# Modulation blocks on more ring slots, and the first input block contracted in two halves

## The diff under test

The first four mod blocks are renumbered: mods 0 and 1 are shift and scale of features 0 to 511, mods 2 and 3 those of features 512 to 1023. The order at the start is now: mods 0 and 1, the tokens turned (ACT modulates chunks 0 to 3 on the way), the first input block contracted over chunks 0 to 3 (`half_contract`), mods 2 and 3, DVE scales chunks 4 to 7, then the other half of the block.

The slots are dealt anew. Mods 11 to 15 have 1, 0, 2, 1, 0 and `even_w_out` comes behind them; mods 16 to 23 have 0, 0, 1, 0, 1, 0, 1, 0. In layer 1 the mods stand behind other groups, and 22 and 23 stand in attention too; `assign(1)`, SP's load of mod 23 inside `pairs(1)` and POOL's gate rows between the first gathers go.

```
-MOD_EARLY = 3
+MOD_EARLY = 2
...
-             {0: ((), (16,)), 1: ((), (17,)), 2: ((), (18,)), 3: ((), (19,)), 4: ((), (20,)), 5: ((), (21,)), 7: ((20, 21), ())})
+             {0: ((), (16,)), 2: ((), (17,)), 4: ((), (18,)), 5: ((), (19,)), 6: ((), (20,)), 7: ((), (21,)),
+              8: ((), (22,)), 9: ((), (23,))})
...
-        for n in range(MOD_FIRST):
-            mod_block(n, (2, 0, 1, 2)[n])
...
+        mod_block(0, 2)
+        mod_block(1, 1)
         big_block(0)
+        mod_block(2, 2)
+        mod_block(3, 1)
         big_block(1)
...
         for m in range(mod_behind(nwin), 16):
-            mod_block(m)
+            mod_block(m, (1, 0, 2, 1, 0)[m - mod_behind(nwin)])
+        for n in range(2):
+            add_block(("wout", 0, n), rows(I["even_w_out"][0], DC)[:, :, n * 512:n * 512 + 512], (DC, 512), 2 - n)
...
+        for m in range(16, MODS):
+            if m == 22:
+                add_block(("wout", 1, 0), rows(I["mla_w_o"][0], DC)[:, :, 0:512], (DC, 512), 2)
+            mod_block(m, (0, 0, 1, 0, 1, 0, 1, 0)[m - 16])
+        add_block(("wout", 1, 1), rows(I["mla_w_o"][0], DC)[:, :, 512:1024], (DC, 512), 1)
...
                 for i in range(PAIRS):
-                    if i == SETS - 1 and layer == 1:
-                        load(blockno[("mod", 23)])
...
+            for h in range(GH):
+                half_contract(("qff", first - 2, h), 0)
             for m in range(MOD_EARLY, MOD_FIRST):
                 modulation(m)
...
-            for c in range(DC):
+            for c in range(4, DC):
                 for g, ts in enumerate((slice(0, P), slice(P, TOK))):
```

More of the change, by code:

```diff
@@ L486, in mod_block @@
         def mod_block(n, slot=2):
-            b = n % 12
-            add_block(("mod", n), I["mod_w"][n // 12].rearrange("(p c) n -> p c n", c=DC)[:, :, b * 512:b * 512 + 512], (DC, 512), slot)
+            add_block(("mod", n), I["mod_w"][n // 12].rearrange("(p c) n -> p c n", c=DC)[:, :, columns_of(n)], (DC, 512), slot)
         WIN = [(0, 512), (512, 768), (768, 1280), (1280, 1792), (1792, 2304), (2304, 2816), (2816, 3328)]
-        for n in range(MOD_FIRST):
-            mod_block(n, (2, 0, 1, 2)[n])
         win = rows(I["even_w_in"][0], DC)
-        wout = [rows(I[name][0], DC) for name in ("even_w_out", "mla_w_o")]
         nwin = len(WIN_ORDER)
         def big_block(n):
[L499 to L504, removed]
+            lo, hi = WIN[WIN_ORDER[n]]
+            add_block(("win", WIN_ORDER[n]), win[:, :, lo:hi], (DC, hi - lo), n % 2)
+        mod_block(0, 2)
+        mod_block(1, 1)
         big_block(0)
+        mod_block(2, 2)
+        mod_block(3, 1)
         big_block(1)
@@ L677, in _ @@
             every_expert(0)
-            for n in range(first1 + RING, blockno[("mod", 23)]):
+            for n in range(first1 + RING, len(blocks)):
                 load(n)
@@ L756, in pairs @@
                         scatter(i)
[L758 removed]
+            weights_arrived(pool, ("mod", MOD_FIRST - 1))
             for d, nm in enumerate(("hgrn_lb_fwd", "hgrn_lb_bwd")):
@@ L834, in contract, with half_contract @@
                     last = nc.tensor.matmul(out, lhs(c), rhs(c), start=(c == 0), stop=(c == chunks - 1))
+                return last
+            def half_contract(key, k):
+                n = number[key]
+                out = bank(key) if k == 0 else banks[n % BANKS]
+                w = block_view(("win", WIN_ORDER[0]))
+                h = key[2]
+                for c in range(4 * k, 4 * k + 4):
+                    last = nc.tensor.matmul(out[:, 0:TOK], w[:, c, h * P:(h + 1) * P], hT[:, c, :], start=(c == 0), stop=(c == DC - 1))
                 return last
@@ L984, in queries_keys @@
                         used(("qT1", g, 1), ("uq", 0))
+                    if g == 2:
+                        used(("qT1", g, 1), ("uq", 1))
                     if g == 3:
-                        for block in (("ukv",), ("uq", 1)):
-                            used(("qT1", g, 3), block)
+                        used(("qT1", g, 3), ("ukv",))
                 def scores(n):
@@ L1266, in _ @@
                 transposed("hT", 0, t)
+            first = WIN_ORDER[0]
+            weights_arrived(pe, ("win", first))
+            for t in range(NT):
+                emptied_now(pe, ("hT", 0, t, 0))
+            for h in range(GH):
+                half_contract(("qff", first - 2, h), 0)
             for m in range(MOD_EARLY, MOD_FIRST):
@@ L1389, in norm @@
                 done(nc.scalar.activation(small[:, 8 + t:9 + t], small[:, 4 + t:5 + t], ACT.Exp, scale=-0.5))
-            def to_features(kind, layer, t):
-                b = filled(act, (kind, layer, t, 0))
-                emptied_by_me(nc.scalar.activation(hT[:, 0:4, t * P:(t + 1) * P],
-                                                   b[:, :].rearrange("p (c n) -> p c n", c=4), ACT.Copy))
             def modulated(kind, layer, t):
                 which, g = (1 if kind == "h2T" else 0), (0 if t == 0 else 1)
-                act.wait_ge(modc_ready, 2 * layer + which + 1)
+                if kind == "hT" and layer == 0:
+                    act.wait_ge(modc_half, 1)
+                else:
+                    act.wait_ge(modc_ready, 2 * layer + which + 1)
                 b = filled(act, (kind, layer, t, 0))
```

79 lines of the change are left out of this document (41 added, 38 removed).

## The program it belongs to

```
mod = silu(c) @ mod_w[l] + mod_b[l]                  # (1024) @ (1024, 6144), for c_ctx and for c
h   = rms_norm(x) * norm_w * (1 + scale1) + shift1   # adaLN in front of the mixer
x   = x + gate1 * mixer(h)                           # layer 0: first h @ even_w_in (1024, 3328)
h2  = rms_norm(x) * norm_w * (1 + scale2) + shift2
x   = x + gate2 * moe(h2)                            # routing, then 16 pairs of experts
y   = rms_norm(x) * final_w                          # after layer 1
```

## Where the time went without the edit

| | |
|---|---|
| median of three runs | 1171.72 us |
| the profiled execution | 1175.2 us, span 1173.3 us |
| PE busy | 969.1 us, 83% of the span |
| DVE, ACT busy | 437.7 us, 242.1 us |
| mean granted TensorE clock | 0.921 |
| HBM read | 312.95 MB |

### Its profile

The page is one execution under the profiler, slowest core; times in us unless marked ns, Lnnn a source line. Parts: engine busy times, 40 slices in busy tenths (PEclk is TensorE's granted clock), DMA queues, the critical chain, the costliest instruction groups (busy, mean ns, idle before and its releaser), DMA issues.

```text
span 1173.3 us, 15187 instructions
## 1 busy us (share of the span) xinstructions
PE 969.1 (83%) x6262; PEld 513.9 (44%) x6262; DVE 437.7 (37%) x943; ACT 242.1 (21%) x525; POOL 107.4 (9%) x131
## 2 busy tenths in 40 slices
PE   4799989776894799978886998879896699988785
PEld 3555554455544333323333645556455233333242
DVE  1446544763425223222226225326235123322135
ACT  2144332332112111000003024324221101000012
POOL 0400000110000111111100200000000211111100
PEclk9899989888997799999898999979896799999897
DMA  9736453654456499999995352545544999999992
GB/s 356 241 144 246 150 186 144 260 208 145 190 239 269 158 416 424 425 425 425 425 396 200 77 194 72 179 146 216 240 190 165 356 417 424 424 425 426 425 400 92
DMA packets 84744, 320.83 MB, mean 273 GB/s; under 512 B 10155, under 2 KB 13755, under 8 KB 60864
## 3 DMA queue, kind: packets, MB, share of 16 engines
q1 hardware_dynamic: 69200, 288.86, 61.8%
q0 software_dynamic: 13696, 26.14, 6.5%
q10 hardware_dynamic: 1776, 4.81, 1.0%
HBM read 312.95 MB, written 26.53 MB: 289 GB/s over the span
## 4 chain that ended last, share of the span: by engine, by line
PE 58%; DMA 23%; DVE 8%; SPq 5%; ACT 3%; issue 2%; ACTq 0%; DVEq 0%; PEldq 0%; POOLq 0%
PE bank L834 27%; DMA ARENA<-in_moe_w_up 15%; PE bank L1179 11%; DMA ARENA<-in_mod_w 7%; PE bank L1209 5%; PE bank L874 4%; SPq L626 3%; SPq L629 2%; PE bank L1166 2%; PE bank L1072 1%; DMA ARENA<-h_dram,ARENA 1%; PE bank L1044 1%; PE bank L1011 1%; PE bank L1189 1%; DVE X L2008 1%
## 5 line engine op out<-in xcount | busy, mean ns | idle before, releaser
L1179 PE MATMUL bank<-ARENA 128*64 128x512 f32 x960 | 228.2, 631 | 38.2 <-DMA ARENA<-in_moe_w_up 36.6
L834 PE MATMUL bank<-ARENA,hT 128*128 128x512 f32 (+3 forms) x480 | 191.3, 558 | 6.9 <-DVEq L2089 3.7
L1179 PEld LDWEIGHTS bank<-ARENA 128*64 128x64 f32 x960 | 76.9, 145 | 186.1 <-issue 183.8
L834 PEld LDWEIGHTS bank<-ARENA,hT 128*128 128x128 f32 x480 | 93.0, 196 | 97.9 <-issue 85.1
L1209 PE MATMUL bank<-ARENA 128*64 128x512 f32 x512 | 116.9, 598 | 15.1 <-ACT ARENA L1515 15.1
L1956 DVE TENSOR_TENSOR ARENA<-bank,ARENA 128x256 f32<-128x256 f32 x32 | 13.6, 425 | 237.1 <-ACT ARENA L1505 237.1
L874 PE MATMUL bank<-ARENA,cond 128*32 128x128 f32 x1536 | 62.8, 332 | 46.4 <-DMA ARENA<-in_mod_w 45.5
L1505 ACT ACTIVATE ARENA<-bank 128x256 f32<-128x256 f32 x32 | 12.3, 384 | 373.7 <-PE bank L1179 351.6
L736 POOL DMA_INDIRECT ARENA<-h_dram,ARENA x32 | 35.9, 1122 | 508.8 <-DVE ARENA L1945 289.4
L874 PEld LDWEIGHTS bank<-ARENA,cond 128*32 128x32 f32 x1536 | 53.1, 134 | 53.9 <-DMA ARENA<-in_mod_w 36.0
L1971 DVE SCALAR_TENSOR_TENSOR GATE<-bank,ARENA,GATE 128x512 f32<-128x512 f32 x60 | 42.3, 746 | 84.5 <-PE bank L1209 84.5
(11 more groups left out here) (314 smaller groups left out, 1001.0 us busy)
## 6 DMA issues: line engine op xcount, KB each, us to landing
ARENA<-in_moe_w_down SPq DMA_DIRECT2D x32, 2048.0 KB, 31.3
ARENA<-in_moe_w_gate SPq DMA_DIRECT2D x30, 2048.0 KB, 26.7
ARENA<-in_moe_w_up SPq DMA_DIRECT2D x30, 2048.0 KB, 31.5
ARENA<-in_mod_w SPq DMA_DIRECT2D x24, 2048.0 KB, 9.9
ARENA<-in_even_w_in SPq DMA_DIRECT2D x6, 2048.0 KB, 8.5
y_dram<-ARENA POOLq DMA_DIRECT2D x2, 3072.0 KB, 12.4
ARENA<-y_dram SPq DMA_DIRECT2D x6, 1024.0 KB, 17.3
GATE<-mod_dram POOLq DMA_DIRECT2D x8, 512.0 KB, 4.9
```

The costliest lines, as they stand in the source:

```text
L834: last = nc.tensor.matmul(out, lhs(c), rhs(c), start=(c == 0), stop=(c == chunks - 1))
L1179: last = nc.tensor.matmul(banks[2 + i % 2][64 * e:64 * e + 64, :], XGT[:, c, 64 * e:64 * e + 64], w[:, e, :, c, :], start=(c == 0), stop=( ...
```

## A guess before measuring

Chain of waits: 15% expert up weights (untouched), 7% modulation weights, the other large shares PE's own work. Terms 17.8 + 17.5 + 5.0 + 1.0 + 0 = 41.3 off 1175.2 give 1133.9; less 3.5, median 1130, range 1119 to 1148.

## Timing with the edit

The kernel now needs 3.5% less time.

The changed kernel takes **1131.64 us** (median of 4 runs, 1127.28 to 1134.18) against 1172.41 for the kernel before (4 runs, 1167.86 to 1176.76): a ratio of 0.9649, 95% interval 0.9599 to 0.9699. The forecast was 1130, in a range of 1119 to 1148. The profiled execution took 1134.18 us, with a span of 1132.4.

A forecast was written before the change was run, and what follows sets the result against it.

The forecast's parts named there:

- Layer 0's attention, -17.8: Mods 11 to 15: 20.6 us of load waits and slow clock go, softmax waits come; bounds -20.6 and -9.
- the 2.8 us of softmax waits: Layer 0's attention: PE waits about 2.8 us in all for shares, copies and exponentials once the load waits go.
- Rival A: Both attentions: the softmax on DVE and ACT holds PE for half the loads' time; +16, 1146 us, chance 0.15.
- Layer 1's attention, -17.5: 19.1 us of waits and slow clock go, mods 22 and 23 add 4.5, 3.1 comes back; bounds -22 and -8.
- mod 22 lands within a microsecond of PE's asking: Layer 1's attention: by 10.14 us a load and about 5 per block in front, landing about 796, use 797.
- rival B: Layer 1: one or two blocks land late behind others in the queue, waits 4 to 5 us; +9, 1139, chance 0.20.
- the prediction's own signs of being right: Among them: PE's mod-weight waits under 2 us in both attentions, layer 1's gap to first gathered tokens 5 to 6 us.
- Routing, -5.0: Layer 1: earlier pair 2 cuts the gap by 5.15 us, mods leaving 0.2, cold slot matmuls +1.3, 0.9 gained before.
- Experts, -1.0: Layer 1's experts: if late pair 2 causes 205.0 against layer 0's 202.2 us, 2.8 go; bounds 0 and -2.8.
- The start, 0: First input block in two halves ends between 62.4 and 64.4 us, before 63.63; bounds +1.5 and -3.3.
- Rival C: The expert stream sets the end regardless, so the change doesn't reach it; 1172 us, chance 0.03.
- D: Bias waits chain the loads, so PE waits for each of the 11 late mods; slower, 1188 us, chance 0.03.

The follow-up runs named there:

- wout_last: The changed kernel with both halves of `mla_w_o` behind mod 23 in the queue of loads; 1125.29 us, ratio 0.9609, on another chip than most runs.
- halves_interleaved: The changed kernel with mods 2 and 3 on PE between heads 0-1 and 2-3 of the first input block's first half; 1130.49 us, ratio 0.9643.
- pair2_late: The changed kernel with the 6 MB of pair 2 of layer 1's experts held until the slot matmuls are done; 1133.47 us, ratio 0.9688.
- start_only: The kernel before with only the new start (first input block in two halves, mods 2 and 3 between); 1169.65 us, ratio 0.9987.
- tables_later: The changed kernel with GpSimd's loads of the small tables held until mod 4 has arrived; 1130.63 us, ratio 0.9631.
- interleaved_tables_later: The changed kernel with the edits of halves_interleaved and tables_later together; 1124.78 us, ratio 0.9588, on another chip than most runs.
- l1_slots_only: The kernel before with only layer 1's slots, mods 22 and 23 in attention, pair 2 not behind mod 23; 1151.31 us, ratio 0.9842.

## Afterwards

### Why the prediction was right, step by step

The mechanism was right: the loads go out earlier, PE's waits for them in both attentions go, but for one, and the routing's gap before the first tokens shrinks by half. The sum was right as well, 41.3 us where the profiled executions differ by 41.0 (1175.2 to 1134.18), but that it came so near is in part luck: two of its terms were off by 2.3 and 3.5 us in opposite directions, and one had no cause.

**Layer 0's attention, -17.8.** From mod 10 to the last transposes the kernel before needs 292.33 - 214.62 = 77.7 us, after 272.33 - 214.69 = 57.6: 20.1 less. The 20.6 of waits and slow clock went as read from the earlier trace rows; 0.84 of them, the last transposes' own, fall behind this stretch, and 0.7 us that no term had were gained ahead of mod 11. The term that was mis-sized is the 2.8 us of softmax waits in their place: the largest such wait is 0.21 us. Rival A, which made it larger still, falls. One reading was too general: after waits of 3.8 us or more not every mod runs in 3.64 us. One mod of the kernel before takes 2.58 after 4.12, and mod 14 has the row below; the sum had both at their own lengths.

```profile
276.54 3.27 PE L874 MATMUL bank<-ARENA,cond 128*32 128x128 f32 x64 [4.10 <-DMA ARENA<-in_mod_w]
```

**Layer 1's attention, -17.5.** From mod 16 to the projection after takes 796.77 - 701.23 = 95.5 us against 832.02 - 722.46 = 109.6 before: 14.0 less. The step that failed is "mod 22 lands within a microsecond of PE's asking". The length of the load was right (10.14 and about 5 for the block in front; measured 15.06), in part by luck: a lone load takes 8.6 to 8.9 us in this stage of the kernel before, and mod 22 had two blocks in front. What was wrong is the time between issue and use: a landing at 796 against a use at 797 leaves, with those 15 us, some 16 from the issue to PE's asking, and there were 12.3 (764.39 to 776.67). So PE stood 2.83 us for the landing, with a mod of 3.15 instead of 1.95 behind it: 4.0. Another 1.6 went to the results at 734.27 and the mod behind them, which ran on a slow clock in that execution (2.83 and 2.23 us; 1.53 and 1.95 in wout_last). So rival B came true in small, and one of the prediction's own signs of being right, waits for mod weights under 2 us in both attentions, was met in layer 0 alone. (Its rows also add up to 19.1 - 4.5 + 3.1 = 17.7, not 17.5.) wout_last, without the wait, has 789.20 - 699.38 = 89.8, 19.7 less than before: my count was too small by some 2 us here as in layer 0, and the late block took more than that back.

On the queue the Trainium skill's page "DMA: Bandwidth & Descriptors", "Queues, rings and completion order", which the prediction drew on for rival B, says that each engine takes up its ring in order. The runs agree: the block behind the half took 15.06 and 15.20 us to land, whichever mod it was, and in none of the twelve traces does a block of weights in SP's queue land before one issued ahead of it. That a block can't overtake another is the prediction's own conclusion; the section lets a later descriptor finish its write before an earlier one. The same section of the Trainium skill says that each engine takes turns between the queue rows that have work for it, packet by packet. The 22.0 us of mod 4 beside GpSimd's tables in halves_interleaved are in keeping with that; no run shows the turns themselves.

**Routing, -5.0.** From the projection to the first gathered tokens: 85.3 before, 80.8 after, 4.5 less. The pieces came as read: the gap fell by 5.08 (forecast 5.15), the cold slot matmuls took 1.27 back (1.3), and what stands ahead of them gave 0.7 (0.2 and 0.9). pair2_late gives 4.3 us of p0 to p3 back by one load.

**Experts, -1.0.** Measured 0.6, but the term had no cause. It rested on layer 0 taking 202.2 us and layer 1 205.0. In the eleven other executions layer 0 takes 203.7 to 206.1, layer 1 204.2 to 205.4, whether pair 2 is early or late: 202.2 was one execution's chance. Nor does the read-back mark the end of the layer's work: in that execution PE's first row behind the experts starts 22.1 us after it (621.92), in start_only 17.6 (618.55 against 600.98), so it was the read-back that came early, not the experts that were faster.

**The start, 0.** The end is as forecast, as far as a column that varies by 3 to 4 us can tell (mod 10 at 214.69 against 214.62; start_only is the same as before within 0.4%). The way isn't quite. I counted an idle stretch of about 3 us ahead of each half: ahead of the second it came, 3.15 us, and that half ran cold in 12.28; ahead of the first PE stood 1.01 us, and it ran warm in 10.56, where I had 12.5. The block ended at 62.85, 0.8 earlier than before, and most of that went to mod 4, for which PE waited 0.67 us.

**The frame.** The prediction took 3.5 us off because the profiled execution lay above the median. The table supports it: p3 to m16, which no kernel here changes, is 324.8 in the execution of before and 321.0 to 323.3 in the others. The profiled execution of after lies above its median too, by 2.5.

Rival C falls, as the first load of layer 1's experts came 35 us earlier (832.20 to 796.95), and so does D, as layer 0's attention has no wait for a mod block. What remains open is why the first half ran warm in some executions and cold in tables_later and pair2_late (12.25 us in both).

### What to carry to other kernels

Read a late load from both ends: when it was issued and what stands in front of it in its queue; moving the block in front by one place only hands the wait to the next one, until everything urgent is ahead of everything that isn't. An edit that gives nothing by itself may be the half of one that does: where two waits end one just behind the other, take both away in one kernel before either is given up. And compare two stages of one execution only after other executions have shown how far such a stage varies, and that the event at which you cut ends the stage.

### What the runs showed that was not expected

- Small loads from another queue can make a big one take half as long again and more: mod 4's 2 MB, behind the 2 MB of the second input block each time, took 22.0 us beside GpSimd's tables (halves_interleaved; 1.17 of the engines' time, 173 GB/s) and at most 13.7 in tables_later and interleaved_tables_later, where they came after it (407 to 409 GB/s with the tables held back).
- The length of a wait doesn't tell how slow PE is after it. The same mod takes 3.64 us after 3.80 and after 6.40, 3.44 after 3.45, 3.15 after 2.83 and 3.61 after 2.75 (l1_slots_only), but 2.58 after 4.12 and 1.95 after 2.31. At the start, the first half-heads kept the full clock after 2.47 us of idle in halves_interleaved (granted clock 1.00 in 28 to 34), and the first half lost it after 1.88 in tables_later (0.50 in 32 to 35).
